# Two output multiplications of the gated delta rule go from VectorE to GpSimd, and two roundings move beside them

## The chip, the cores and the metric

The kernel runs on one core of one Trainium2 chip. The metric is device time in microseconds, from one launch of the whole program; three runs of the kernel before gave 2735.11 (median), 2734.95 and 2738.89.

## The reference

The program computes two small model blocks one after the other, for a sequence of 512 tokens and a width of 1024. The first block has two layers of gated feed-forward parts around a chunked linear attention and a sparse attention. The second has a gated delta rule mixer ("GDN") and a forgetting attention. Only the GDN mixer is touched here:

```
qkv, z, b, a = split(h @ w_in)                      # 16 value heads of 128
q, k, v = split(silu(causal_depthwise_conv(qkv)))   # then l2norm of q and k
T = inverse(eye + strict_lower(kb @ k^T * decay))   # per chunk of 64 tokens: "the solve"
u, w = T @ vb, T @ (kb * exp(g))
per chunk: v_new = u - w @ state; o = q_dec @ state + attn @ v_new
           state = state * g_last + k_dec^T @ v_new
o = rmsnorm(o, norm_w) * silu(z)                    # <- the gated output
return o @ w_out
```

The change concerns the last two lines: the product of the normed output with silu(z), and how its result is split in two parts for the product with `w_out`.

## The kernel before

Every large product is made of three matmuls of 512 columns: each float32 operand x is split in a high part (rounded to the fp32r format) and a low part (x minus the high part), and high times high, low times high and high times low are added up in a PSUM bank. ScalarE writes the high parts (`w_hi`, L261), VectorE the low ones (`w_lo`, L267), TensorE multiplies (L281).

The GDN mixer handles its 16 value heads in 8 turns of two heads (h = 0, 1), written out one after the other. A turn j does three things at once, which are interleaved by hand:

- the chain of pair j: products of k and q (`kt`, `kk`, `qk`), the 16x16 diagonal blocks of the solve on VectorE (L3030), then the solve's products on 64x64 blocks, each started with the function `halves` (L2495): `f` and `g`, then `f2`, `v`, `y`, `at`, and then the recurrence over the 4 chunks of 128 tokens (`vn`, `o`, `ds`, `ks`);
- the projections and convolutions of pair j+1 (TensorE L281, ScalarE L2724 and L2729, VectorE L2973), and GpSimd's preparation of its decay matrices in the function `front`;
- the output of pair p = j-1: norm (`normed`, L3009), gate (`gated`, L3015), high part (`high`, L2819), low part (`low`, L3020), and the product with `w_out` (`out_tile`, L2526 to L2528), whose first tile O0 waits for `lo_1`, the second low half.

The first turn has no pair p; turns 1 to 6 ("mid") have all three; turn 7 ("last") has no pair j+1. The 6 mid turns run from about 1924 us to 2332 us and repeat every 68.7 us.

Each engine has one queue, and its order is that of the code. An engine waits on semaphores counted by named steps: `dve.wait_ge(*GdnOut.act.after("hi_0", p))` waits until ScalarE has finished step `hi_0` of pair p. What TensorE does while the chain's next operand is made is given by the table `GDN_BESIDE`: after each step of the chain it names the units (projection quarters such as `v03`, output tiles such as `O0`) to run next. In a mid turn one unit (`v03`) follows `g`, one (`v10`) `f2`, two (`v11 v12`) `v`, and `v13 O0` follow `y`. In the last turn nothing follows `g` or `f2`, and `O0` follows `v`.

Around the change the waits are these. `f2` waits for `gb`, the second of two PSUM copies (L3092) that VectorE makes of the result of `g`. `v` waits for `f2b` (VectorE, L3096) and `f2a` (ScalarE). `y` waits for `vb`, the second of two additions (L3030, `gdn_W<-gdn_W,bank`, 64x512) that VectorE makes of the result of `v`. GpSimd's `front` of a mid turn waits for `vb` too.

Of the kernel before, what the change touches and what calls it, by code (L numbers as in the profile page):

```python
# [5 lines left out]
ALU = mybir.AluOpType  # L6
# [111 lines left out]
def first_and_second_block(nc, a, out):  # L118

    with ExitStack() as ctx:  # L120
        def sem(name):
            return ctx.enter_context(nc.semaphore(name))
# [2160 lines left out]
        def both(names):  # L2283
            return [f"{n}_{h}" for n in names for h in range(2)]
# [87 lines left out]
        class GdnOut:  # L2372

            act = Steps(sem("gdn_out_act"), ["ln", "rs_1", "half_0", "rs_0"] + both(["hi"]))
            dve = Steps(sem("gdn_out_dve"), ["on_1", "on_0"] + both(["o", "lo"]))

        class GdnEnd:

# [26 lines left out]
        def gdn_gate(at, i, h):  # L2405

            t = at.t - 2 + h
            return (block_done, SPLIT + at.b - 1 + h + i * 16), bank[t % BANKS], (tile_free, BANKS + t + i * 28), (tile_free, BANKS + t + 1 + i * 28)
# [5 lines left out]
        def first(h):  # L2414
            return bank[(4, 7)[h]]
# [287 lines left out]
        def gdn_act(act, after):  # L2703
# [111 lines left out]

            def high(p):
                for h in range(2):
                    act.wait_ge(*GdnOut.dve.after(f"o_{h}", p))
                    act.activation(G.o_hi[h][:], G.sq[h][:], ACT.Copy).then_inc(*GdnOut.act.done(f"hi_{h}"))  # L2819

            def turn(j, p, i, at):
                pe, dve, pool, own = ((lambda n, S=S: act.wait_ge(*S.after(n, j))) for S in (H.pe, H.dve, H.pool, H.act))
                odd, more = 1 - gdn_odd(at), at.kind != "last"

                def run(step, out, src, f, **kw):
                    act.activation(out, src, f, **kw).then_inc(*H.act.done(step))

                def splits(point):
                    for n in GDN_SPLITS[at.kind].get(point, "").split():
                        split(at, i, n)  # L2830

                def halves(x):
                    return x.rearrange("p (c x) -> p c x", x=INV_PART)
                if p is not None:
                    inverse_roots(p)
                pe("kt")
                run("kc", G.k_tok[:], second(0)[:], ACT.Copy)
                splits("start")
                for h in range(2):
                    pe(f"vt_{h}")  # L2840
                    run(f"vc_{h}", G.v_tok[h][:], second(1 - h)[:], ACT.Copy)
                splits("vc")
                if p is not None:
                    for h in range(2):
                        gate(h, *gdn_gate(at, i, h)[:3])
                if more:
                    pool("qd_1")
                    conv(0, j + 1, i, at, odd)
                    conv(1, j + 1, i, at, odd)
                a, b = slice(0, P // 2), slice(P // 2, P)  # L2850
                pe("f")
                run("fa", G.F[a, :], first(0)[a], ACT.Copy)
                run("fb", G.F[b, :], first(1)[b], ACT.Copy)
                splits("f")
                pe("f2")
                run("f2a", G.F2[a, :], first(0)[a], ACT.Copy)
                run("c", G.CY[a, :], first(0)[b], ACT.Copy)
                if more:
                    silu(0, i, at, odd)
                    conv(2, j + 1, i, at, odd)  # L2860
                if p is not None:
                    high(p)
                splits("f2")
                pe("y")
                run("y", G.CY[b, :], first(0)[b], ACT.Copy)
                run("bt", G.T[b, :, b], halves(first(1)[b]), ACT.Copy)
                if more:
                    silu(1, i, at, odd)
                    squares(j + 1, odd, p)
                    conv(3, j + 1, i, at, odd)  # L2870
                else:
                    for h in range(2):
                        gate(h, at.through(f"z{h}", i), at.bank(f"z{h}"), (tile_free, BANKS + at.tile[f"z{h}"]))
                pe("at")
                run("ct", G.T[a, :, b], halves(first(1)[a]), ACT.Copy)
                if more:
                    sums(j + 1)
                for t in range(TT):
                    if not more and t == TT - 1:
                        act.preload_act_table_set("natural_log_exp_and_others")  # L2880
                    for h in range(2):
                        pe(f"vn{t}_{h}")
                        if t >= 2:
                            pe(f"o{t - 2}_{h}")
                            pe(f"ds{t - 2}_{h}")
                        run(f"vn{t}_{h}", G.W1[h][:, (1 + t % 2) * P:(2 + t % 2) * P], first(h)[:, (t % 2) * P:(t % 2) * P + P], ACT.Copy,
                            scale=G.beta[:, bass.ds((j * 2 + h) * TT + t, 1)])
                    splits(f"vn{t}")
                    if more and t == 0:
                        for u in (2, 3):  # L2890
                            silu(u, i, at, odd)
                    if more and t == 1:
                        act.preload_act_table_set("natural_log_exp_and_others")
                        roots(j + 1)
                        decays(j + 1)
                    if more and t == 2:
                        gate_rows(j + 1)
                for h in range(2):
                    pe(f"o{TT - 1}_{h}")
                    run(f"sq_{h}", G.W3[h][:], second(h)[:], ACT.Square)  # L2900
                for h in range(2):
                    if more:
                        act.wait_ge(*N.pool.after("n_q", j + 1))
                    run(f"oc_{h}", G.sq[h][:], second(h)[:], ACT.Copy, scale=par[:, R_GDNN:R_GDNN + 1])
                splits("end")
# [18 lines left out]
        def gdn_dve(dve):  # L2924
# [21 lines left out]
            p = GDN_QK - 1  # L2946
# [61 lines left out]
                    dve.wait_ge(*H.act.after(f"oc_{h}", p))  # L3008
                    dve.tensor_tensor(G.sq[h][:], G.sq[h][:], G.W5[h][:], ALU.mult).then_inc(*GdnOut.dve.done(f"on_{h}"))  # L3009

            def gated(p, gates):
                for h in range(2):
                    dve.wait_ge(*GdnOut.dve.after(f"on_{h}", p))
                    dve.wait_ge(*gates[h])
                    dve.tensor_tensor(G.sq[h][:], G.sq[h][:], G.zs[h][:], ALU.mult).then_inc(*GdnOut.dve.done(f"o_{h}"))  # L3015

            def low(p):
                for h in range(2):
                    dve.wait_ge(*GdnOut.act.after(f"hi_{h}", p))
# [2 lines left out]
            def turn(j, p, i, at):  # L3022
# [6 lines left out]
                def tt(step, out, x, y, op):  # L3029
                    dve.tensor_tensor(out, x, y, op).then_inc(*done(step))  # L3030
# [53 lines left out]
                if more:  # L3084
                    if p is not None:
                        dve.wait_ge(*gdn_gate(at, i, 1)[3])
                    conv(0, j + 1, i, at, odd)
                if p is not None:
                    gated(p, [gdn_gate(at, i, h)[3] for h in range(2)])
                pe("g")  # L3090
                for n, r, src in (("ga", a, second(0)), ("gb", b, second(1))):
                    dve.tensor_copy(G.m[r, :], src[r]).then_inc(*done(n))  # L3092
# [2 lines left out]
                pe("f2")  # L3095
                dve.tensor_copy(G.F2[b, :], first(1)[b]).then_inc(*done("f2b"))  # L3096
                splits("vc")
                if p is not None:
                    low(p)
                pe("v")  # L3100
                own("hb")
                for n, r, src in (("va", a, second(0)), ("vb", b, second(1))):
                    tt(n, G.V[r, :], G.V1[r, :], src[r], ALU.add)
                splits("f")
                if more:
                    conv(1, j + 1, i, at, odd)
# [51 lines left out]
        def gdn_pool(pool):  # L3158
# [27 lines left out]
            pool.wait_ge(*G.prep_dve.after("negb"))  # L3186
            front(0, 0)

            def turn(j, p, i, at):
                act, dve = ((lambda n, S=S: pool.wait_ge(*S.after(n, j))) for S in (H.act, H.dve))  # L3190

                def tt(step, out, x, y, op):
                    pool.tensor_tensor(out, x, y, op).then_inc(*H.pool.done(step))
                if p is not None:
                    pool.wait_ge(*H.pe.after(f"o{TT - 1}_1", p))
                    pool.wait_ge(*H.dve.after("P", p))
                pool.wait_ge(*N.pool.after("n_q", j))
                for h in range(2):
                    pool.wait_ge(*N.act.after(f"eg_{h}", j))
                    tt(f"qd_{h}", G.qdec[h][:], G.qT[:], G.eg_row[h][:], ALU.mult)  # L3200
                by_row16 = [P, INV_BLOCK, 2 * TT]
                tt("eye", G.inv[:, :, :], eye16[:, :].rearrange("p (i c) -> p i c", c=1).to_broadcast(by_row16),
                   ones[:, 0:1].rearrange("p (i c) -> p i c", c=1).to_broadcast(by_row16), ALU.mult)
                act("kc")
                for h in range(2):
                    tt(f"kd_{h}", t3(G.kdec[h]), t3(G.k_tok), by_col(G.kd, j * 2 + h), ALU.mult)
                if at.kind != "last":
                    dve("PT" if p is None else "vb")
                    front(j + 1, 1 - gdn_odd(at))
# [767 lines left out]
```

## Time and profile before

| | |
|---|---|
| median of three runs | 2735.11 us |
| the profiled execution, its own time | 2736.56 us |
| its span (first to last instruction) | 2734.8 us |
| TensorE busy | 98% of the span |
| VectorE, ScalarE, GpSimd busy | 65%, 47%, 33% |
| mean granted TensorE clock | 0.998 of full speed |
| share of TensorE in the chain that ended last | 89% |

The time of the profiled execution is 1.8 us more than its span. "Idle" in the rows of an engine is the time ahead of an instruction in which nothing ran on that engine, with the one that released it behind the arrow; "issue" means that the profile shows no releaser. The matmuls' ends are modelled and overlap the next one's start, so that distances between starts say more than durations: in a full stream of 512-column matmuls one starts every 0.23 us.

### The profile page before, as it was taken

The page shows a single profiled execution, that of the slowest core. Times are in us where ns is not written, and L with a number is a line of the kernel's source. Part 1 is how long each engine was busy: PE and PEld are TensorE (multiplying, and loading weights), DVE is VectorE, ACT ScalarE, POOL GpSimd, SP SyncE. Part 2 cuts the span into 40 slices and gives each one's busy share as a digit, 9 for nine tenths or more (in the row PEclk, how much of TensorE's full clock was granted, in tenths as well). Part 3 has the DMA queues.
Part 4 walks back from the last instruction along what each step waited for, and adds up shares of the span by engine and source line. Part 5 has one row for each costly group of instructions (what it writes and reads, how often), then busy time and mean ns, then how long its engine had stood idle before and what let it go on. Part 6 is the DMA issues. An engine that isn't in the chain of part 4 may idle for free.

```text
span 2734.8 us, 40987 instructions
## 1 busy us (share of the span) xinstructions
PE 2681.2 (98%) x15550; PEld 2223.8 (81%) x15550; DVE 1787.3 (65%) x2641; ACT 1274.7 (47%) x2008; POOL 899.6 (33%) x751
## 2 busy tenths in 40 slices
PE   8999999999999999999999999999999999899998
PEld 6998888789888898887788998877777777777777
DVE  7974336569753687635956887348777777676664
ACT  4542232445323453223554543345555555467775
POOL 5520013136431264403733545104422222122232
PEclk9999999999999999999999999999999999999999
DMA  5343332223553325533213256322222222122222
GB/s 144 87 123 93 96 82 78 82 80 101 170 159 94 96 85 157 175 96 85 78 31 90 83 145 181 106 70 71 78 70 70 70 70 63 44 78 65 66 62 70
DMA packets 484876, 255.94 MB, mean 94 GB/s; under 512 B 17843, under 2 KB 478422, under 8 KB 484710
## 3 DMA queue, kind: packets, MB, share of 16 engines
q1 hardware_dynamic: 484534, 253.40, 32.4%
q8 instruction: 111, 1.82, 0.3%
q14 instruction: 55, 0.45, 0.1%
q10 hardware_dynamic: 176, 0.27, 0.0%
HBM read 251.51 MB, written 2.13 MB: 93 GB/s over the span
## 4 chain that ended last, share of the span: by engine, by line
PE 89%; DVE 6%; ACT 2%; issue 1%; POOL 1%; DMA 0%; SPq 0%; DVEq 0%; ACTq 0%; POOLq 0%
PE bank L281 60%; PE bank L978 12%; PE bank L2495 1%; PE bank L2526 1%; PE bank L2528 1%; DVE w_lo L267 1%; PE bank L2527 1%; DVE dsa_work L2191 1%; PE bank L3435 1%; PE bank L3427 1%; DVE small L2185 1%; PE bank L2640 1%; PE bank L3460 1%; DVE gdn_blocks L3030 1%; PE bank L1569 1%
## 5 line engine op out<-in xcount | busy, mean ns | idle before, releaser
L267 DVE TENSOR_TENSOR w_lo<-w_raw,w_hi 128x1024 fp32r<-128x1024 f32 x365 | 463.1, 1271 | 463.2 <-ACT w_hi L261 443.8
L281 PE MATMUL bank<-x_hi,w_hi 128*128 128x512 f32 x1808 | 737.7, 408 | 6.0 <-DVE w_lo L267 4.2
L281 PE MATMUL bank<-x_lo,w_hi 128*128 128x512 f32 x1808 | 707.8, 391 | 0.6 <-DVE x_lo L623 0.6
L281 PE MATMUL bank<-x_hi,w_lo 128*128 128x512 f32 x1808 | 707.5, 391 | 0.0
L261 ACT ACTIVATE w_hi<-w_raw 128x1024 fp32r<-128x1024 f32 x349 | 366.9, 1056 | 489.7 <-PE bank L281 440.7
L281 PEld LDWEIGHTS bank<-x_hi,w_hi 128*128 128x128 f32 x1808 | 340.4, 188 | 88.1 <-issue 16.5
L281 PEld LDWEIGHTS bank<-x_hi,w_lo 128*128 128x128 f32 x1808 | 340.1, 188 | 74.3
L281 PEld LDWEIGHTS bank<-x_lo,w_hi 128*128 128x128 f32 x1808 | 341.1, 189 | 68.1 <-DVE x_lo L623 3.9
L468 POOL TENSOR_TENSOR sumsq<-sumsq,sq 128x512 f32<-128x512 f32 x56 | 90.3, 1613 | 711.8 <-ACT sq L456 711.2
L281 PE MATMUL bank<-h_hi,w_hi 128*128 128x512 f32 x768 | 300.3, 391 | 0.0
L281 PE MATMUL bank<-h_hi,w_lo 128*128 128x512 f32 x768 | 299.0, 389 | 0.0
L281 PE MATMUL bank<-h_lo,w_hi 128*128 128x512 f32 x768 | 298.8, 389 | 0.0
L281 PEld LDWEIGHTS bank<-h_hi,w_hi 128*128 128x128 f32 x768 | 144.2, 188 | 30.6
L281 PEld LDWEIGHTS bank<-h_hi,w_lo 128*128 128x128 f32 x768 | 144.2, 188 | 30.5
L281 PEld LDWEIGHTS bank<-h_lo,w_hi 128*128 128x128 f32 x768 | 144.2, 188 | 29.4
L978 PE MATMUL bank<-t_hi,w_hi 128*128 128x256 f32 x512 | 146.1, 285 | 0.7 <-DVE w_lo L1192 0.7
L978 PE MATMUL bank<-t_lo,w_hi 128*128 128x256 f32 x512 | 144.8, 283 | 0.0
L978 PE MATMUL bank<-t_hi,w_lo 128*128 128x256 f32 x512 | 144.8, 283 | 0.0
L716 POOL TENSOR_TENSOR sumsq<-sumsq,ada_hi 128x512 f32<-128x512 f32 x48 | 62.1, 1293 | 160.9 <-DVE ada_hi L702 160.9
L978 PE MATMUL bank<-x_hi,w_hi 128*128 128x256 f32 x384 | 109.2, 284 | 0.3
L978 PE MATMUL bank<-x_lo,w_hi 128*128 128x256 f32 x384 | 108.7, 283 | 0.0
L978 PE MATMUL bank<-x_hi,w_lo 128*128 128x256 f32 x384 | 108.6, 283 | 0.0
(542 smaller groups left out, 5070.1 us busy)
## 6 DMA issues: line engine op xcount, KB each, us to landing
w_raw<-in_ffn_wi_dram SPq DMA_DIRECT2D x176, 512.0 KB, 3.8
w_raw<-in_ffn_wo_dram SPq DMA_DIRECT2D x64, 512.0 KB, 3.5
w_raw<-in_ada_w_dram SPq DMA_DIRECT2D x48, 512.0 KB, 4.8
w_raw<-in_a_w_in_dram SPq DMA_DIRECT2D x48, 512.0 KB, 4.0
w_raw<-in_b_w_in_dram SPq DMA_DIRECT2D x32, 512.0 KB, 4.0
w_raw<-in_ffn_wo_dram SPq DMA_DIRECT2D x32, 384.0 KB, 3.1
w_raw<-in_even_w_in_dram SPq DMA_DIRECT2D x16, 512.0 KB, 4.0
w_raw<-in_a_w_out_dram SPq DMA_DIRECT2D x16, 512.0 KB, 3.5
```

The costliest lines, as they stand in the source:

```text
L261: act.activation(w_hi[b % SPLIT][:], w_raw[raw % RAW][:], ACT.Copy).then_inc(w_hi_done, 1)
L267: dve.tensor_tensor(w_lo[s][:], w_raw[raw_of(b) % RAW][:], w_hi[s][:].bitcast(F32), ALU.subtract).then_inc(w_lo_done, 1)
L281: mm = pe.matmul(out, lhs[:, w], rhs(kt), start=first and kk == 0 and m == 0, stop=last and kk == len(kts) - 1 and m == 2)
L468: pool.tensor_tensor(sumsq[:], sumsq[:], sq[k % 2][:], ALU.add).then_inc(sum_added, 1)
L716: pool.tensor_tensor(dst, x, y, ALU.add).then_inc(ada_added, 1)
L978: mm = pe.matmul(out, lhs[:, w], rhs[:, k, :], start=first and k == 0 and m == 0, stop=k == 3 and m == 2, skip_group_check=True)
L1569: pe.matmul(out[:], w_hi[b % SPLIT][:, w], h_hi[:, x], start=first and kt == kts[0], stop=False)
L2185: dve.max(S.top8, w).then_inc(*s.done(f"top{t}_{k}"))
L2191: dve.match_replace(w, S.top8, w, TAKEN).then_inc(*s.done(f"out{t}_{k}"))
L2495: mm = pe.matmul(out[:, c * INV_PART:(c + 1) * INV_PART], lhs(c), rhs(c), start=True, stop=True)
L2526: pe.matmul(out[:], w_hi[s][:, x], G.o_hi[h][:], start=h == 0, stop=False)
L2527: pe.matmul(out[:], w_hi[s][:, x], G.o_lo[h][:], start=False, stop=False)
```

## The change

It has three parts. The function `gated` (two multiplications `sq = sq * zs` of 128x512) leaves VectorE, where it stood behind the convolution of q and ahead of the copies of `g`, and goes to GpSimd, behind the two `kd` multiplications and a wait for the solve's product `f`. The function `high` on ScalarE goes ahead of the SiLU of q and the first tap of the next convolution. The function `low` on VectorE goes from ahead of the additions `va`, `vb` to behind them.

```diff
         class GdnOut:
             act = Steps(sem("gdn_out_act"), ["ln", "rs_1", "half_0", "rs_0"] + both(["hi"]))
-            dve = Steps(sem("gdn_out_dve"), ["on_1", "on_0"] + both(["o", "lo"]))
+            dve = Steps(sem("gdn_out_dve"), ["on_1", "on_0", "lo_0", "lo_1"])
+            pool = Steps(sem("gdn_out_pool"), ["o_0", "o_1"])
...
# ScalarE
             def high(p):
                 for h in range(2):
-                    act.wait_ge(*GdnOut.dve.after(f"o_{h}", p))
+                    act.wait_ge(*GdnOut.pool.after(f"o_{h}", p))
...
                 run("c", G.CY[a, :], first(0)[b], ACT.Copy)
+                if p is not None:
+                    high(p)
                 if more:
                     silu(0, i, at, odd)
                     conv(2, j + 1, i, at, odd)
-                if p is not None:
-                    high(p)
...
# VectorE
                     conv(0, j + 1, i, at, odd)
-                if p is not None:
-                    gated(p, [gdn_gate(at, i, h)[3] for h in range(2)])
                 pe("g")
...
                 splits("vc")
-                if p is not None:
-                    low(p)
                 pe("v")
                 own("hb")
                 for n, r, src in (("va", a, second(0)), ("vb", b, second(1))):
                     tt(n, G.V[r, :], G.V1[r, :], src[r], ALU.add)
+                if p is not None:
+                    low(p)
...
# GpSimd
+            def gated(p, gates):
+                for h in range(2):
+                    pool.wait_ge(*GdnOut.dve.after(f"on_{h}", p))
+                    pool.wait_ge(*gates[h])
+                    pool.tensor_tensor(G.sq[h][:], G.sq[h][:], G.zs[h][:], ALU.mult).then_inc(*GdnOut.pool.done(f"o_{h}"))
...
                     tt(f"kd_{h}", t3(G.kdec[h]), t3(G.k_tok), by_col(G.kd, j * 2 + h), ALU.mult)
+                if p is not None:
+                    pool.wait_ge(*H.pe.after("f", j))
+                    gated(p, [gdn_gate(at, i, h)[3] for h in range(2)])
                 if at.kind != "last":
                     dve("PT" if p is None else "vb")
                     front(j + 1, 1 - gdn_odd(at))
```

VectorE's queue in a mid turn, before, from the convolution of q (`gdn_qT`) to the low part of the next weight; `gdn_W_1_240` is the copy of `g`, `gdn_W_0_243` that of `f2`, `gdn_W_1_244` the sum after `v`:

```order
L2973 SCALAR_TENSOR_TENSOR gdn_qT<-bank,par,gdn_qT 128x509
L3015 TENSOR_TENSOR gdn_sq_212<-gdn_sq_212,gdn_zs_223 128x512
L3015 TENSOR_TENSOR gdn_sq_213<-gdn_sq_213,gdn_zs_224 128x512
L3092 COPY gdn_W_1_240<-bank 64x512 x2
L3030 TENSOR_TENSOR gdn_W_1_242<-bank,ident 64x512 x2
L3096 COPY gdn_W_0_243<-bank 64x512
L267 TENSOR_TENSOR w_lo_63<-w_raw_55,w_hi_59 128x1024
L3020 TENSOR_TENSOR gdn_o_lo_204<-gdn_sq_212,gdn_o_hi_202 128x512
L3020 TENSOR_TENSOR gdn_o_lo_205<-gdn_sq_213,gdn_o_hi_203 128x512
L3030 TENSOR_TENSOR gdn_W_1_244<-gdn_W_1_242,bank 64x512 x2
L267 TENSOR_TENSOR w_lo_60<-w_raw_52,w_hi_56 128x1024
```

The same stretch now (line numbers of the changed kernel):

```order
L2974 SCALAR_TENSOR_TENSOR gdn_qT<-bank,par,gdn_qT 128x509
L3085 COPY gdn_W_1_240<-bank 64x512 x2
L3025 TENSOR_TENSOR gdn_W_1_242<-bank,ident 64x512 x2
L3089 COPY gdn_W_0_243<-bank 64x512
L267 TENSOR_TENSOR w_lo_63<-w_raw_55,w_hi_59 128x1024
L3025 TENSOR_TENSOR gdn_W_1_244<-gdn_W_1_242,bank 64x512 x2
L3015 TENSOR_TENSOR gdn_o_lo_204<-gdn_sq_212,gdn_o_hi_202 128x512
L3015 TENSOR_TENSOR gdn_o_lo_205<-gdn_sq_213,gdn_o_hi_203 128x512
L267 TENSOR_TENSOR w_lo_60<-w_raw_52,w_hi_56 128x1024
```

The two multiplications ahead of the copy of `g` are gone, and the two low halves now stand between the sums and the low part of a weight.

GpSimd's queue in the same turn, now; `gdn_kdec` are the `kd` multiplications, `gdn_dec` the start of `front`:

```order
L3192 TENSOR_TENSOR gdn_kdec_227<-gdn_k_tok,gdn_cols 128x512
L3192 TENSOR_TENSOR gdn_kdec_228<-gdn_k_tok,gdn_cols 128x512
L3186 TENSOR_TENSOR gdn_sq_212<-gdn_sq_212,gdn_zs_223 128x512
L3186 TENSOR_TENSOR gdn_sq_213<-gdn_sq_213,gdn_zs_224 128x512
L3164 TENSOR_TENSOR gdn_dec_208<-gdn_gb_206,not_above 128x512
L3164 TENSOR_TENSOR gdn_dec_209<-gdn_gb_207,not_above 128x512
```

The two multiplications stand between `kd` and `front`; before, nothing stood there.

VectorE's queue in the last turn, now, from the copy of `g` on; there is no convolution and no weight's low part between `f2` and the sums:

```order
L3085 COPY gdn_W_1_240<-bank 64x512 x2
L3025 TENSOR_TENSOR gdn_W_1_242<-bank,ident 64x512 x2
L3089 COPY gdn_W_0_243<-bank 64x512
L3025 TENSOR_TENSOR gdn_W_1_244<-gdn_W_1_242,bank 64x512 x2
L3015 TENSOR_TENSOR gdn_o_lo_204<-gdn_sq_212,gdn_o_hi_202 128x512
L3015 TENSOR_TENSOR gdn_o_lo_205<-gdn_sq_213,gdn_o_hi_203 128x512
L267 TENSOR_TENSOR w_lo_63<-w_raw_55,w_hi_59 128x1024
```

Here too the low halves went behind the sums. TensorE's own order is the same in both kernels.

## Rows read from the trace of the kernel before

**Rows 1.** Page, busy time of TensorE: us (share) xinstructions

```profile
PE 2681.2 (98%) x15550; PEld 2223.8 (81%) x15550; DVE 1787.3 (65%) x2641; ACT 1274.7 (47%) x2008; POOL 899.6 (33%) x751
```

**Rows 2.** TensorE's waits, 1840 to 2400 us: us in total, times, longest

```profile
PE bank L2495 <- issue: 7.6, 6, 1.6
...
PE bank L2495 <- DVE gdn_W L3030: 1.8, 6, 0.3
```

**Rows 3.** Timeline, TensorE, a mid turn: start us, us, instruction [idle before <-releaser]

```profile
2015.34 0.40 PE L281 MATMUL bank<-x_hi,w_lo 128*128 128x512 f32 x1
2016.93 0.27 PE L2495 MATMUL bank<-gdn_W,gdn_W 64*64 64x64 f32 x2 [1.20 <-issue]
...
2019.28 0.40 PE L281 MATMUL bank<-x_hi,w_lo 128*128 128x512 f32 x1
2019.61 1.15 PE L2495 MATMUL bank<-gdn_W,gdn_W 64*64 64x64 f32 x32
...
2023.31 0.39 PE L281 MATMUL bank<-x_hi,w_lo 128*128 128x512 f32 x1
2024.01 0.24 PE L2495 MATMUL bank<-gdn_W,gdn_W 64*64 64x64 f32 x1 [0.31 <-DVE gdn_W L3030]
...
2036.10 0.71 PE L2635 MATMUL bank<-gdn_W,gdn_kT 128*128 128x128 f32 x4
```

**Rows 4.** Timeline, VectorE, the same turn

```profile
2014.23 1.28 DVE L3015 TENSOR_TENSOR gdn_sq<-gdn_sq,gdn_zs 128x512 f32<-128x512 f32 x2
2015.43 1.40 DVE L3092 COPY gdn_W<-bank 64x512 f32<-64x512 f32 x2
...
2018.19 0.69 DVE L3096 COPY gdn_W<-bank 64x512 f32<-64x512 f32 x1
...
2021.13 1.29 DVE L3020 TENSOR_TENSOR gdn_o_lo<-gdn_sq,gdn_o_hi 128x512 fp32r<-128x512 f32 x2 [1.00 <-ACT gdn_o_hi L2819]
2022.46 1.40 DVE L3030 TENSOR_TENSOR gdn_W<-gdn_W,bank 64x512 f32<-64x512 f32 x2
2023.89 1.23 DVE L267 TENSOR_TENSOR w_lo<-w_raw,w_hi 128x1024 fp32r<-128x1024 f32 x1
...
2035.77 0.48 DVE L3141 COPY gdn_W<-bank 128x128 f32<-128x128 f32 x2
```

**Rows 5.** Timeline, ScalarE, the same turn

```profile
2013.25 1.21 ACT L2826 ACTIVATE gdn_W<-bank 64x512 f32<-64x512 f32 x2 [4.48 <-PE bank L2495]
...
2018.14 1.21 ACT L2826 ACTIVATE gdn_W<-bank 64x512 f32<-64x512 f32 x2 [2.59 <-PE bank L2495]
...
2020.48 1.14 ACT L2819 ACTIVATE gdn_o_hi<-gdn_sq 128x512 fp32r<-128x512 f32 x2
```

**Rows 6.** Timeline, GpSimd, the same turn

```profile
2023.94 3.58 POOL L3171 TENSOR_TENSOR gdn_dec<-gdn_gb,not_above 128x512 f32<-128x512 f32 x2 [26.57 <-DVE gdn_W L3030]
...
2042.59 1.29 POOL L3178 TENSOR_TENSOR gdn_kT<-gdn_kT,gdn_sq 128x512 f32<-128x512 f32 x1 [13.08 <-ACT gdn_sq L2749]
```

**Rows 7.** Timeline, GpSimd and VectorE ahead of the first turn

```profile
1862.71 4.29 POOL L3181 TENSOR_TENSOR gdn_dn_off<-gdn_dec,gdn_cols 128x512 f32<-128x512 f32 x2
...
1863.75 2.35 DVE L267 TENSOR_TENSOR w_lo<-w_raw,w_hi 128x1024 fp32r<-128x1024 f32 x2
```

**Rows 8.** Timeline, TensorE, the last turn

```profile
2355.55 1.13 PE L2495 MATMUL bank<-gdn_P,gdn_E 64*64 64x64 f32 x32
...
2360.27 1.15 PE L2495 MATMUL bank<-gdn_W,gdn_W 64*64 64x64 f32 x32 [0.89 <-DVE gdn_W L3096]
2362.58 0.47 PE L2526 MATMUL bank<-gdn_o_hi,w_hi 128*128 128x512 f32 x1 [1.16 <-issue]
```

**Rows 9.** Timeline, VectorE, the last turn

```profile
2356.72 1.41 DVE L3092 COPY gdn_W<-bank 64x512 f32<-64x512 f32 x2
...
2361.19 1.29 DVE L3020 TENSOR_TENSOR gdn_o_lo<-gdn_sq,gdn_o_hi 128x512 fp32r<-128x512 f32 x2 [1.02 <-ACT gdn_o_hi L2819]
2362.51 1.40 DVE L3030 TENSOR_TENSOR gdn_W<-gdn_W,bank 64x512 f32<-64x512 f32 x2
```

More of the change, by code:

```diff
@@ L3009, in normed @@
                     dve.tensor_tensor(G.sq[h][:], G.sq[h][:], G.W5[h][:], ALU.mult).then_inc(*GdnOut.dve.done(f"on_{h}"))
[L3011 to L3015, printed above, removed]
             def low(p):
```

## The prediction, made before the changed kernel ran

> **What bounds the kernel now.** The page's busy table comes first: TensorE is busy for 2681.2 of 2734.8 us [rows 1], so only what shortens its remaining waits can shorten the program. The second view is the list of TensorE's waits in the stretch of the GDN mixer [rows 2]. It holds one wait per mid turn at L2495 without a releaser ("issue", 6 times, 7.6 us in all) and one of 0.3 us per mid turn at L2495 released by VectorE's L3030 (6 times, 1.8 us). The third view, the timelines of a mid turn, says what they are [rows 3 to 5]. The 1.20 us stands ahead of `f2` at 2016.93, though the profile names no releaser: VectorE's two copies of `g` start at 2015.43 and take 1.40, to 2016.83, and `f2` starts 0.10 later. They start so late because the two gated products hold VectorE from 2014.23. The 0.31 stands ahead of `y` at 2024.01: the sums of `v` end at 2022.46 + 1.40 = 2023.86, because the two low halves, which waited 1.00 for the high halves, held VectorE until then. So both waits are made by the output work of pair p, and both are on TensorE, the bound.
>
> **The mid turns: `f2`.** Taking the two products away lets the copies start 2015.43 - 2014.23 = 1.20 earlier [rows 4], if `g` is there. A result of `halves` reaches its reader about 1.2 us after its start: `f2` starts at 2016.93, ScalarE reads it at 2018.14 [rows 3, 5]. ScalarE reads `f` at 2013.25; `g` follows `f` by one product; two such take 1.13 and 1.15 us [rows 8] and overlap the next a little, so I take 1.0 from start to start, and `g` is readable at about 2014.25, just when VectorE is free. The copies end at 2015.63 and `f2` can start at 2015.73. TensorE is ready at the same time: its last matmul before is at 2015.34, and without a wait the next product starts 0.33 behind it (2019.28 to 2019.61 [rows 3]), 2015.67. Gain 1.20 us, the whole wait but 0.06.
>
> **The mid turns: `v` and `y`.** With `f2` at 2015.73, `v` is due at 2019.61 - 1.20 = 2018.41. It needs the copy L3096, which now can end at about 2017.7, and ScalarE's pair, at 2018.14 + 1.21 - 1.20 = 2018.15 [rows 4, 5]: both in time. The sums of `v` start 1.2 after it, at 2019.60, with nothing ahead of them, and end at 2021.0. TensorE comes to `y` at 2023.31 + 0.33 - 1.20 = 2022.44, so no wait is left. Before, the distance was 0.70 (2023.31 to 2024.01); 0.33 now. Gain 0.37 us. Together 1.57 us per mid turn.
>
> **What follows in a mid turn must keep pace.** VectorE runs without a pause from the low halves at 2021.13 to the state copies at 2035.77 + 0.48 = 2036.25, which TensorE's L2635 (starting 2036.10 with the first head) needs [rows 3, 4]: hardly any slack. Now that unbroken run begins with the sums at 2019.60, so it is 1.53 earlier. TensorE is 1.57 earlier: I take the smaller, 1.53. Times 6 turns: 9.2 us.
>
> **GpSimd's products.** The nearest row is its product of two SBUF tiles of the same size, 1.29 us [rows 6]. They start when `f` is readable, 2013.25 [rows 5], and end at 2015.8. ScalarE asks for them after its pair of `f2`, at 2018.15. The upper bound per product is what the first of two showed that met a VectorE operation, 3.58 - 1.29 = 2.29 [rows 6]: 2 x 2.29 ends at 2017.8, still in time. A lower bound of 1.0 changes nothing either. So they cost 0, hidden under `f2`'s copies and unit; cover would be gone only beyond 4.9 us for the two. Behind them in GpSimd's queue is `front`, which waits for `vb` at 2021.0 anyway. ScalarE's high halves then end at 2019.3 instead of 2021.6, and its SiLU of q and first tap are later behind them by 1.1 less the 1.2 gained: cost 0. The low halves start behind the sums at 2021.0 with their input ready and end at 2022.35. O0, behind `y` and one unit more (1.0 and 1.4 us), asks for them after 2024.8: hidden, with 2.4 us to spare.
>
> **The last turn loses.** `f2` gains nothing: `g` starts at 2355.55 and is readable 1.2 later, at 2356.75, and the copies already start at 2356.72 [rows 8, 9]; the products before them were hidden under `g`. So `v` stays at 2360.27. But here O0 stands right behind `v` and waits for `lo_1`. Before: low halves at 2361.19, O0 at 2362.58, 1.39 later. Now the sums come first: they can start at 2360.27 + 1.20 = 2361.47, the low halves 1.43 later (2022.46 to 2023.89 [rows 4]), 2362.90, and O0 1.39 behind, 2364.29. Loss 1.71 us; `y` stands behind O0 and its sums are long ready, so the loss is whole. Bounds: not under 1.4 (two sums of 0.7), not over 2.7 (sums and low halves both serial behind `v` with no overlap).
>
> **Sum.** -9.2 + 1.7 = -7.5 us on the span of 2734.8, which gives 2727.3. The profiled execution took 2736.56, 1.45 more than the median of the runs; the part outside the span doesn't change, so the difference goes on the median: 2735.11 - 7.5 = 2727.6.
>
> **Rival A: GpSimd gets in between VectorE's operations, and the kernel gets slower.** In a mid turn `front` is released by the same `vb` behind which VectorE now has three operations with two SBUF inputs (`low` twice, L267) instead of one. The two engines exclude each other there: GpSimd's two products of 1.29 take 3.58 when released 0.05 behind a w_lo of 1.23 [rows 4, 6]. If GpSimd takes its turn behind each low half, VectorE is later by 2 x 1.29 = 2.6. The unbroken run then reaches the state copies 2.6 - 1.53 = 1.05 later than before, and so does TensorE: 6 x 1.05 + 1.7 = +8.0, 2743.1. With one turn taken: 6 x (1.29 - 1.53) + 1.7 = +0.3, 2735.4. It decides from a delay of about 1.25 us per turn. Against it: two w_lo ran back to back in 2.35 while GpSimd's second product stood waiting, its pair taking 4.29, which leaves (4.29 - 2.35) / 2 = 1.0 for each alone [rows 7]. So a VectorE stream without gaps keeps GpSimd out, and the three here have no gap, as the high halves and the weight's high part are ready.
> The Trainium skill, page "SBUF — State Buffer", section "Who interferes with whom", says that a VectorE instruction with two SBUF inputs and a GpSimd instruction that reads SBUF exclude each other, and that the one issued first holds the shared ports for its whole instruction. The trace agrees on the exclusion. Read instruction by instruction the rule would let the waiting GpSimd product in after the first low half, which is rival A in full; the row of the two w_lo speaks for a hold over a whole stream.
>
> **Rival B: only `f2` gains.** If another late input holds `y` or a later product back, for instance the state copies by more than I allow, the mid turns give 1.20 or 0.9 only: 6 x 1.2 - 1.7 = 5.5, 2729.6, down to 6 x 0.9 - 1.7 = 3.7, 2731.4. For it: the slack at L2635 is near zero. Against it: everything there hangs on `v` or on the run that begins with its sums, and moves with them.
>
> **Rival C: the last turn's loss is taken up** by its later waits for VectorE. Then 2725.9. Against it: those are latencies of the recurrence, which begins behind O0.
>
> **Rival D: GpSimd's products come late** (over 4.9 us), so that ScalarE stands and the low halves reach O0 late. Each us over gives up to 6 us; nothing in the rows shows such a product. The products would then also meet VectorE's stream. With 1 us: 2733.6.
>
> **Chances.** Forecast 0.67; B 0.13; A with one turn 0.06, with two 0.05; C 0.05; D 0.04. A measurement of this kernel can tell about 0.2%, 5.5 us, from no change. The forecast's own range, 2726.2 to 2729.2, lies beyond that; with C and a small part of B faster is 0.76, same 0.17 (most of B, A with one turn, D), slower 0.07. The range reaches up into B and A's single turn: 2725.2 to 2732.6.
>
> **What would show it.** In the changed profile: no wait ahead of `f2` and `y` in the mid turns and a period of 67.2 instead of 68.7 us; GpSimd's products of 1.3 us right behind `f`; the low halves and the L267 behind them at their old durations, with GpSimd's `front` drawn out instead to about 5 us for its first pair; in the last turn a wait of about 2.9 instead of 1.16 ahead of O0. I'd be wrong if VectorE's low halves or L267 are drawn out by 1.3 us, or if new waits stand at L2635 or L2640.

## The result: slower by 0.18%, and the profile after

| | before | after |
|---|---|---|
| median of 16 runs | 2736.39 us | 2741.9 us |
| lowest and highest | 2734.95, 2738.89 | 2737.59, 2743.94 |
| span of the profiled execution | 2734.8 us | 2742.1 us |
| period of a mid turn in it | 68.75 us | 68.94 us |
| last turn in it, from `f` to L2658 (L2659 after) | 31.4 us | 36.1 us |

The ratio of after to before is 1.0018, with a 95% interval of 1.0012 to 1.0025. Forecast were 2727.6 us and a range of 2725.2 to 2732.6. The period is the mean of the five distances between the first starts of L2658 (L2659 after), TensorE's product `bank<-gdn_W,ones`, in the six mid turns. The last row goes from 2354.59 to 2386.00 before and from 2357.27 to 2393.41 after.

TensorE's waits in the GDN stretch of the changed kernel (us in total, times, longest):

```profile
PE bank L2636 <- DVE gdn_W L3134: 5.7, 7, 1.0
...
PE bank L2527 <- issue: 2.9, 1, 2.9
PE bank L2527 <- DVE gdn_kT L2974: 1.8, 6, 0.3
...
PE bank L2641 <- ACT gdn_T L2827: 1.2, 6, 0.2
...
PE bank L2496 <- issue: 0.4, 1, 0.4
```

Against [rows 2]: the six waits ahead of `f2` (7.6 us) have shrunk to one of 0.4, and the six ahead of `y` (1.8) are gone. Three others have come, in each mid turn 0.3 at an output tile, 0.2 at L2641 and 0.8 to 1.0 at L2636, a product of the recurrence, and in the last turn 1.16 has become 2.9 [rows 8]. About 1.5 us of waits per mid turn went, and 1.4 came. These rows don't hold the whole difference: by them a mid turn would be 0.1 us shorter, and its period is 0.19 longer.

VectorE in a mid turn, after. It is the turn whose `f` starts at 2013.79; to compare with [rows 4], where `f` starts at 2012.06, take off 1.73:

```profile
2021.35 1.40 DVE L3025 TENSOR_TENSOR gdn_W<-gdn_W,bank 64x512 f32<-64x512 f32 x2 [0.67 <-PE bank L2496]
2022.79 2.38 DVE L3015 TENSOR_TENSOR gdn_o_lo<-gdn_sq,gdn_o_hi 128x512 fp32r<-128x512 f32 x2
2025.09 2.30 DVE L267 TENSOR_TENSOR w_lo<-w_raw,w_hi 128x1024 fp32r<-128x1024 f32 x1
```

GpSimd in the same turn:

```profile
2015.03 2.54 POOL L3186 TENSOR_TENSOR gdn_sq<-gdn_sq,gdn_zs 128x512 f32<-128x512 f32 x2 [15.93 <-PE bank L2496]
2022.83 3.48 POOL L3164 TENSOR_TENSOR gdn_dec<-gdn_gb,not_above 128x512 f32<-128x512 f32 x2 [5.26 <-DVE gdn_W L3025]
```

Up to the sums all went as planned: they start at 2019.62 on the clock of [rows 4], 1.5 earlier than the low halves' 2021.13 and 2.8 earlier than the sums did. But then the low pair takes 2.38 us instead of 1.29, and the weight's low part 2.30 instead of 1.23: 2.16 us that VectorE spends waiting for GpSimd. One instruction at a time, GpSimd's first `front` product runs from 2022.83 to 2024.62, VectorE's second low half runs from 2023.39 for 1.78 us, GpSimd's second product from 2024.58 to 2026.3, and VectorE's L267 ends behind it. They alternate. GpSimd came 0.05 us behind the start of the first low half (2022.79) and waited for it; the second low half then waited for GpSimd.

In the last turn (TensorE):

```profile
2360.89 0.27 PE L2496 MATMUL bank<-gdn_W,gdn_W 64*64 64x64 f32 x2 [1.55 <-DVE gdn_W L3085]
...
2362.94 1.97 PE L2496 MATMUL bank<-gdn_W,gdn_W 64*64 64x64 f32 x32 [0.89 <-DVE gdn_W L3089]
2367.78 0.76 PE L2527 MATMUL bank<-gdn_o_hi,w_hi 128*128 128x512 f32 x1 [2.87 <-issue]
```

The wait of 2.87 is the one that was forecast (1.16 + 1.71). But `v` takes 1.97 us instead of 1.15, and the tile's later matmuls start every 0.43 us (2368.34, 2368.77, 2369.20) instead of 0.23. The stretches of the same profile (busy time of each engine, then the granted clock, DMA share, GB/s) say why: the clock was at 0.50, the lower of TensorE's two levels, 1.2 GHz, for all of 2364 to 2372 us, and it had fallen earlier, between 2362 and 2364 (0.64 on average), ahead of the wait for O0.

```profile
2362.00:2364.00 2.00, 1.11 (x23) 1.09 (x22) 0.84 (x2) 1.88 (x4) 0.00 (x0) 0.64 0.05 11
2364.00:2372.00 8.00, 5.13 (x50) 3.94 (x48) 3.80 (x5) 1.29 (x2) 0.00 (x0) 0.50 0.19 51
```

So two places are to be explained, the six mid turns, which should have been 1.5 us shorter each and are 0.2 longer, and the last turn, which is 4.7 us longer instead of 1.7. The remaining 1.4 us of the difference between the two spans lie ahead of the first mid turn, where nothing was changed. They are no effect of the change: the first L2659 starts at 1922.03, the first L2658 before at 1920.56, and in a second profile of the kernel before (e7) at 1922.09.

### The profile page after: what moved, and what is told of

Read it like the earlier page. It is cut to its first block, busy times and chain, and to the rows that moved or that the text cites. A ratio compares the mean times of both kernels' runs of the same rounds, so it can differ in the third digit from the quotient of the medians.

```text
span 2742.1 us, 40987 instructions
## 1 busy us (share of the span) xinstructions
PE 2687.2 (98%) x15550; PEld 2228.9 (81%) x15550; DVE 1791.1 (65%) x2627; ACT 1275.0 (46%) x2008; POOL 922.4 (34%) x765
## 4 chain that ended last, share of the span: by engine, by line
PE 87%; DVE 9%; ACT 2%; issue 1%; POOL 1%; DMA 0%; SPq 0%; DVEq 0%; ACTq 0%; POOLq 0%
PE bank L281 59%; PE bank L978 12%; DVE w_lo L267 2%; PE bank L2496 1%; DVE gdn_vT L2974 1%; DVE dsa_work L2191 1%; PE bank L3437 1%; DVE small L2185 1%; PE bank L3429 1%; PE bank L2527 1%; PE bank L3462 1%; DVE gdn_blocks L3025 1%; PE bank L2529 1%; PE bank L1569 1%; PE bank L2528 1%
## 5 line engine op out<-in xcount | busy, mean ns | idle before, releaser
L267 DVE TENSOR_TENSOR w_lo<-w_raw,w_hi 128x1024 fp32r<-128x1024 f32 x365 | 469.1, 1289 | 461.2 <-ACT w_hi L261 441.9
```

The costliest lines, as they stand in the source:

```text
L267: dve.tensor_tensor(w_lo[s][:], w_raw[raw_of(b) % RAW][:], w_hi[s][:].bitcast(F32), ALU.subtract).then_inc(w_lo_done, 1)
```

## The experiments

The theory was that the low halves' new place is the whole loss: in the mid turns because GpSimd's `front`, released by the same `vb`, gets in between VectorE's operations, in the last turn because O0 waits. Its main rival was that the products on GpSimd, or ScalarE's new order, cost the time.

| kernel | median us, before beside it | mid turn, us |
|---|---|---|
| after | 2741.9, 2736.4 | 68.94 |
| e1: low halves ahead of the sums | 2727.9, 2737.8 | 67.15 |
| e2: the same in the last turn alone | 2738.7, 2737.8 | 68.96 |
| e3: `front` waits for `lo_1` | 2732.1, 2737.8 | 67.13 |
| e4: before, low halves alone moved | 2748.0, 2737.8 | 70.13 |
| e5: e1 with the high halves late | 2728.1, 2737.3 | 67.58 |
| e6: low halves behind L267 | 2742.9, 2737.3 | 68.86 |
| e9: `front` in the other order | 2738.0, 2737.3 | 68.45 |
| e10: e2 and e3 together | 2728.4, 2737.3 | 67.17 |

**e1, the low halves back ahead of the sums.**

```diff
                 splits("vc")
+                if p is not None:
+                    low(p)
                 pe("v")
...
-                if p is not None:
-                    low(p)
                 splits("f")
```

> The changed kernel, but the low halves stay ahead of the sums of v in every turn, as before the change; the two gated products are on GpSimd and the high halves are ahead of the SiLU of q. Theory (the low halves behind the sums cost it all: GpSimd's front, released by the same vb, gets in between VectorE's operations, and in the last turn O0 waits for the low halves and the clock falls): the high halves now end at the time of the copy of f2, so the low halves fit between w_lo and the end of v and hold nothing up; mid turns 1.4 to 1.57 us shorter than before, last turn as before: 2736.4 - 9 = about 2727.4, period 67.2. Rival (the products on GpSimd or ScalarE's new order are what costs): not under 2735.

Measured: 2727.92 us, ratio 0.9959 (0.9945 to 0.9972), mid turn 67.15 us. VectorE in a mid turn of e1:

```profile
2083.96 1.29 DVE L3015 TENSOR_TENSOR gdn_o_lo<-gdn_sq,gdn_o_hi 128x512 fp32r<-128x512 f32 x2
2085.28 1.40 DVE L3025 TENSOR_TENSOR gdn_W<-gdn_W,bank 64x512 f32<-64x512 f32 x2
2086.71 1.23 DVE L267 TENSOR_TENSOR w_lo<-w_raw,w_hi 128x1024 fp32r<-128x1024 f32 x1
```

and GpSimd beside it:

```profile
2086.76 3.56 POOL L3164 TENSOR_TENSOR gdn_dec<-gdn_gb,not_above 128x512 f32<-128x512 f32 x2 [5.85 <-DVE gdn_W L3025]
```

The low pair follows the L267 ahead of it at once and ends before the sums have to start, and behind the sums only L267 is left to meet GpSimd, which waits for it, as in [rows 4, 6]. GpSimd's two `gated` products take 2.54 us, as in the changed kernel. The products on GpSimd and the earlier high halves are good for all that was forecast of the mid turns, and the rival falls. This kernel beats both.

**e2, the low halves back in the last turn alone.** The edit is that of e1, with the conditions `not more` ahead of the sums and `more` behind them.

> The changed kernel, but in the last turn alone the low halves stay ahead of the sums. Theory: the mid turns keep their collision (+0.2 us each, +1.2 in all), the last turn loses its wait of 2.87 us ahead of O0 and with it the halved clock: -4.7 against the changed kernel, about 2737.4. If the fall of the clock isn't caused by that wait: only -1.7, about 2740.2.

Measured: 2738.74 us, 1.0 above the kernel before that ran beside it (ratio 1.0005, 0.9995 to 1.0014); the changed kernel was 5.5 above. So the last turn alone is worth about 4.5 us; the intervals of the two ratios leave this open by some 3 us either way. The time lies between the two that were expected (2737.4 and 2740.2). In the profile the wait ahead of O0 is 1.16 again. The clock isn't cured, though, and so the theory, by which it would fall only with the long wait, holds in part: the last turn still takes 32.9 us (2355.44 to 2388.36), 1.5 more than before.

**e3, GpSimd's `front` a step later.**

```diff
                     dve("PT" if p is None else "vb")
+                    if p is not None:
+                        pool.wait_ge(*GdnOut.dve.after("lo_1", p))
```

> The changed kernel, but GpSimd's front of a mid turn waits for the second low half too, so that it can't get in between the two. Theory: the low pair takes 1.29 again instead of 2.38 and the weight's low part 1.23 instead of 2.30, mid turns 67.2 us instead of 68.9; the last turn keeps its 4.7: 2741.9 - 10 = about 2732. Rival (VectorE's delay has another cause): 2740 to 2742.

Measured: 2732.07 us, ratio 0.998 (0.9971 to 0.9989), mid turn 67.13 us. VectorE in a mid turn of e3:

```profile
2017.15 1.29 DVE L3015 TENSOR_TENSOR gdn_o_lo<-gdn_sq,gdn_o_hi 128x512 fp32r<-128x512 f32 x2
2018.36 1.22 DVE L267 TENSOR_TENSOR w_lo<-w_raw,w_hi 128x1024 fp32r<-128x1024 f32 x1
```

With the low halves where the change put them, and only GpSimd held back, the mid turns are as short as in e1. So the collision is the whole cost there: 68.94 - 67.13 = 1.81 us per mid turn, 10.9 in six, against a gain of 68.75 - 67.13 = 1.62, 9.7 in six. The last turn keeps its wait of 2.87.

**e4, the kernel before with the low halves alone moved.** The edit is the third part of the change by itself.

> The kernel before with only the low halves moved behind the sums; products on VectorE and high halves where they were. Theory: the wait ahead of f2 (1.2 us) stays, the collision with GpSimd's front makes VectorE later by about 1.3 us net per mid turn, and the last turn loses 1.7 to 4.7: 2736.4 + 6 x 1.3 + 1.7 to 4.7 = 2746 to 2749. Rival (the products on GpSimd cost): at most 1.7 above before, 2738.

Measured: 2748.0 us, ratio 1.0033 (1.0021 to 1.0046), mid turn 70.13 us, 1.4 above before. The low pair takes 2.38 and L267 behind it 2.30, to the digit as in the changed kernel. The collision is there without any product of the output on GpSimd: it comes from the low halves' place.

**e5, GpSimd's products without ScalarE's new order.** The edit against e1:

```diff
-                if p is not None:
-                    high(p)
                 if more:
                     silu(0, i, at, odd)
                     conv(2, j + 1, i, at, odd)
+                if p is not None:
+                    high(p)
```

> As e1 (gated products on GpSimd, low halves ahead of the sums in every turn), but the high halves stay behind ScalarE's SiLU of q and first tap, as before the change: GpSimd's products alone are moved. Theory: the high halves end about 1.2 us later than in e1, so the sums end about 0.4 us after TensorE is ready for y: 6 x 0.4 = 2.4 us of e1's gain go, about 2730 with e1 at 2727.9. Rival (the high halves' place is worth nothing): 2728.

Measured: 2728.11 us, ratio 0.9967 (0.9955 to 0.9979), mid turn 67.58 us, 0.4 more than in e1, with the wait of 0.31 ahead of `y` back. The trace bears out the theory (0.4 was expected); the medians of e1 and e5 lie 0.2 us apart, and five and six runs can't settle a difference of 2.6.

**e6, the low halves behind the weight's low part.** The two parts behind the sums change places: `splits("f")`, then `low(p)`.

> The changed kernel, but the low halves stand behind the weight's low part, so the stream behind the sums is L267, low, low. It tells apart two readings of how GpSimd gets in. Reading 1 (a VectorE stream without gaps that begins with a long operation keeps GpSimd out, as two w_lo did in 2.35 us ahead of the first turn): the low pair takes 1.29, mid turns 67.2, about 2732. Reading 2 (a waiting GpSimd product gets in behind each VectorE operation): the low pair is drawn out by about 2 x 1.1 us, mid turns as in the changed kernel or worse by up to 0.9 us each, because O0 waits for the low halves too: 2742 to 2747.

Measured: 2742.92 us, ratio 1.002 (1.0011 to 1.003). VectorE in a mid turn of e6:

```profile
2021.81 1.23 DVE L267 TENSOR_TENSOR w_lo<-w_raw,w_hi 128x1024 fp32r<-128x1024 f32 x1
2022.95 3.46 DVE L3015 TENSOR_TENSOR gdn_o_lo<-gdn_sq,gdn_o_hi 128x512 fp32r<-128x512 f32 x2
```

The operation at the head of the stream is untouched, each of the two behind it waits 1.1 us for a GpSimd product, 3.46 - 1.29 = 2.17 together. Reading 2 holds here, that of an exchange after each operation; a long operation at the head doesn't help.

**e7 and e8, the two kernels once more, for the clock.**

> The kernel before once more, for the clock in the last turn. Theory (the clock can fall in the last turn of any version, because the waits ahead of f, f2 and v are the same in all): TensorE's clock falls there in some executions of this kernel too, by 0 to 3 us. Rival (only the changed kernel's wait ahead of O0 brings it down): 1.00 throughout the last turn.

> The changed kernel once more, for the same question: mid turns of 68.9 us again, low pair 2.38 us again; the last turn is longer than before by 1.7 us plus 0 to 3 us by the clock, and where it falls it does so from the product v on, ahead of the wait for O0.

e7 (one run, 2738.05 us) has the clock at 1.00 through the last turn, which takes 31.4 us (2356.18 to 2387.57), as in the first profile; this is what its rival had said of this kernel. e8 (one run, 2741.25 us) again has 68.9 us mid turns and a last turn of 35.5 us (2355.30 to 2390.78), which is 4.1 more: 1.7 are the wait and 2.4 the clock. That it would fall from `v` on was wrong: `v` took 1.15, and the clock fell during the wait. Over all profiles: in the kernels whose O0 waits longer (after twice, e3, e4, e6, e9) the clock fell in every one, at a cost of 1.5 to 3.0 us (its last turn less 31.4 and the added waits). In those that keep the old last turn it fell in three (e1, e2, e10; 1.5 to 1.9 us) and stayed at 1.00 in three (before twice, e5). So the rival of e7, that only the changed kernel's wait brings the clock down, doesn't hold either. Where it fell, it had sometimes begun ahead of the wait: `v` took 1.97 in the first profile of after, in e1, e6 and e10, but 1.15 in e2, e3, e4, e8 and e9.

That two traces of the kernel before show no fall there doesn't mean that it has none. Its 22 runs beside e1 to e4 have mean granted clocks from 0.996 to 0.999; the three at 0.999 took 2734.6 us on average, the five at 0.996 took 2738.7. The two profiled executions have 0.998. So the clock is lowered for longer in some executions of this kernel than in its traces, and no trace shows where. Read from traces alone, e1, e5 and e10 should gain 7 to 8 us and e2 should lose 2.7; they were timed 9.0 to 9.9 faster and 1.0 slower. The missing 1 to 2 us would fit such lowered clocks in the medians of the kernel before, which is an estimate and not shown. By the same sums e4 and e9 are 2.1 and 1.3 us better than their traces, e6 and the changed kernel 0.3 to 0.4, and e3 is 0.8 worse.

**e9, GpSimd's first products of the other kind.**

```diff
-  tensor_tensor(dec, gb,  by_row(not_above), ALU.add)        # da
-  tensor_tensor(dec, dec, by_col(g), ALU.subtract)           # db
+  tensor_tensor(dec, gb,  by_col(g), ALU.subtract)           # da
+  tensor_tensor(dec, dec, by_row(not_above), ALU.add)        # db
```

> The changed kernel, but GpSimd's front does its subtraction of the column of g first and adds the mask second (both orders give the same sum). So the first two GpSimd products behind vb are of the kind with one full SBUF operand and a column (1.04 us alone), the kind that waited through two w_lo ahead of the first turn, instead of the kind with two full operands. Theory 1 (the kind decides: the column kind is kept out by a whole VectorE stream): low pair 1.29, mid turns about 67.2, about 2732. Theory 2 (the kind doesn't matter, a waiting product gets in behind each operation): low pair drawn out by about 0.8 to 0.9, w_lo too, as these products are 0.25 shorter: mid turns 68.5 to 68.9, 2739 to 2742.

Measured: 2737.98 us, ratio 1.0004 (0.9995 to 1.0014), mid turn 68.44 us. VectorE in a mid turn of e9:

```profile
2019.58 2.14 DVE L3015 TENSOR_TENSOR gdn_o_lo<-gdn_sq,gdn_o_hi 128x512 fp32r<-128x512 f32 x2
2021.64 2.06 DVE L267 TENSOR_TENSOR w_lo<-w_raw,w_hi 128x1024 fp32r<-128x1024 f32 x1
```

Each is drawn out by 0.85 and 0.83 us instead of 1.09 and 1.07: the delay follows the length of the GpSimd product that gets in, and the column kind gets in too. Theory 2 holds in its mechanism; the period and the time lie just under the ranges that it gave (68.5 to 68.9, 2739 to 2742).

**e10, both cures.** The edits of e2 and e3 together.

> The changed kernel with both cures: in the last turn the low halves are ahead of the sums, in the mid turns they stay behind, and front waits for the second low half. Theory (two separate costs that add up, and the place of the low halves in the mid turns is otherwise worth nothing): mid turns 67.1 as in e1 and e3, last turn without the 2.87 us wait, so as e1: 2727.9, 1.7 to 4 less than e3's 2732.1.

Measured: 2728.35 us, ratio 0.9967 (0.9955 to 0.998), mid turn 67.17 us. The costs add up, and with both removed the place of the low halves in the mid turns makes no difference.

## Why the prediction was wrong

Step by step, by its own parts:

- `f2`: right. The six waits went from 7.6 us to one of 0.4, as the copies of `g` start behind the convolution.
- `v` and `y`: right. The wait ahead of `y` is gone. The gain of both, with nothing in the way, is 1.62 us per mid turn (e3), where 1.53 stood in the sum.
- GpSimd's products: right. 2.54 us for the two, hidden. e1 shows that they cost nothing.
- The last turn: the wait was right to 0.01 us (2.87 ahead of O0), but not all that hangs on it. Timed, the last turn costs about 5.5 - 1.0 = 4.5 us (after against e2), and in the traces 4.7 and 4.1, where 1.7 stood in the sum. The rest is TensorE's clock, which the prediction took as given; it is a second term that was sized wrong.
- **The step that failed** is the sentence that a VectorE stream without gaps keeps GpSimd out, on which the low halves behind the sums were costed at nothing. They cost 1.81 us per mid turn, more than the whole gain of 1.62. The chance of 0.11 for rival A rested on it, and rival A is what happened, in its form with two turns of GpSimd. It was drawn from one row pair, two w_lo that ran in 2.35 us while a GpSimd product took 3.29 [rows 7]. In the place where the low halves were put, in all 6 mid turns of the changed kernel and of e4, e6 and e9, GpSimd got in after every operation. The rule of the Trainium skill's page "SBUF — State Buffer", section "Who interferes with whom", that the shared ports are held for one instruction, was set against that row in the prediction, and was the right one here.
- The trace of the kernel before could have said so. In the feed-forward part, where back-to-back `TENSOR_TENSOR` operations with two SBUF inputs on VectorE meet a GpSimd product, GpSimd came in between two of them 44 times, as here (each VectorE operation takes 0.68 undisturbed):

```profile
118.44 1.78 DVE L1186 TENSOR_TENSOR w_lo<-w_raw,w_hi 128x512 fp32r<-128x512 f32 x1
120.14 1.78 DVE L1235 TENSOR_TENSOR h_lo<-prod,h_hi 128x512 fp32r<-128x512 f32 x1
...
119.63 1.74 POOL L1325 TENSOR_TENSOR w_both<-w_raw,w_raw 128x512 f32<-128x512 f32 x1
```

- Against them, a GpSimd product waited for two such operations 8 times: 7 at `x_sum<-x_part` (L927 and L929, 3.92 us, of which the last 2.26 lie behind VectorE's second operation), and the row of the prediction. That row is a near tie. In the 8 profiles that show it (both kernels twice, e2, e4, e6, e10) the first w_lo starts 0.01 to 0.04 us behind a product of GpSimd. In e1, e3, e5 and e9 it starts 0.06 to 0.18 us behind one, and there the engines alternate at the same two operations. In e1 they take 4.23 us instead of 2.35 [rows 7]:

```profile
1863.51 4.23 DVE L267 TENSOR_TENSOR w_lo<-w_raw,w_hi 128x1024 fp32r<-128x1024 f32 x2
```

- Rival A came near the time by number (2743.1 against 2741.9), in part by luck, as it left out the clock and its own size was too large: it said +1.05 us per mid turn, the trace shows +0.19. GpSimd's turns delay VectorE by 1.09 and 1.07, not 1.29 each, and VectorE's run wasn't quite unbroken, as the prediction had read: ahead of an L267 at 2033.96 it paused for 0.33 us before, waiting for a weight's high part. In the changed kernel this pause is gone, so it took up some of the delay. e3 gives what is left, 1.81 us of 2.16.

By the traces, the mid turns cost 6 x (1.81 - 1.62) = 1.1 us, and e2, which keeps only them, was timed 1.0 above before. In the last turn the two profiles of the changed kernel show 1.7 for the wait and 3.0 and 2.4 for the clock: 5.2 to 5.8 us in all, and 5.5 were measured. That these meet so well is partly luck, as the same sums for e1, e2, e5 and e10 miss their times by 1 to 2 us.

What stays open: why the product of [rows 7] waited for two operations, and those at `x_sum` too. The column kind of the product isn't enough to keep it out (e9), nor is a long operation at the head (e6). For [rows 7] the start within 0.04 us of VectorE's goes with it, but the products at `x_sum` start 0.15 us behind VectorE's operation. And what decides whether the clock falls in the last turn: the longer wait for O0 was there each time that it cost most, but three kernels without it had it fall too.

## What to carry to other kernels

Taking work off the engine that feeds the bound one pays only if nothing new meets it: before moving an operation with two SBUF inputs on VectorE, look for what its neighbour releases on GpSimd, and cost each such operation behind that release, from the second on, at up to one product of GpSimd (here 1.09 and 1.07 us), as it can get in after each. The same stretch of code can stand in two kinds of turns; cost the move in each, as the last turn here has its consumer one step earlier. One row against a rule is a reason to look for every row of its kind, here 44 against 8, before forecasting by it.

## What the runs showed of the hardware that was not expected

- When both have operations with SBUF inputs ready, VectorE and GpSimd mostly alternate (in the rows counted above, 44 times against 8): stream L3015, L3015, L267 against GpSimd's products gives 2.38 + 2.30 us instead of 1.29 + 1.23, the same in the changed kernel and in e4. With GpSimd products of 1.04 us instead of 1.29 it is 2.14 + 2.06 (e9).
- TensorE's clock at 0.50 for about 10 us in the last turn (2362.5 to 2372.8) costs up to 3.0 us: more than the wait of 1.71 that the change had added there. Ahead of its fall TensorE had waited 0.90, 1.55 and 0.89 us with little work between. The kernel before has the same three waits (0.85, 1.55, 0.89) and kept 1.00 in both of its traces.
